# First two pairs of a Winograd MLP: own banks, operand sums formed during the projection before; late squares in PSUM

## The diff under test

Four things are changed. (1) Pairs 0 and 1 get PSUM banks of their own (`banks(p)`), the norm's bank is 5 instead of 7, and the norm's small matmuls move from inside pair 0 to its end and into pair 1. (2) T2 and T4 of a tile are formed, rounded and split in the loop over the tiles of x, as each tile ends, T4 from T2's bank by one further subtraction instead of three; only the last tile's part and T3 are left for after the loop. (3) GpSimd writes two of the four weight sums over raw weights that are spent, in place of slots of the ring, in a new order of its work. (4) In the last group the squares for the next stage's norms go to PSUM banks 0 to 3 (all of the first kind, the second kind for the first six tiles) instead of SBUF, and the next stage's first matmuls wait until the banks are read.

The diff, cut to its core:

```diff
+    IN_BANKS = 6
+
+    def squares(self, n, k):
+
+        if n and k >= self.IN_BANKS:
+            return self.sq[n]
+        return self.c.ps[:, 2 - 2 * n:4 - 2 * n, :].rearrange("p b n -> p (b n)")
+
+    def square(self, act, k, n=0, scale=1.0):
+        if k > 1:
+            act.wait_ge(self.added, 2 * (k - 2) + n + 1)
+        act.activation(self.squares(n, k) if k else self.acc[n], self.c.x[:, k], ACT.Square, scale=scale).then_inc(self.squared, 1)
+
+    def dve_add(self, dve, k):
+        for n in range(2):
+            dve.wait_ge(self.squared, 2 * k + n + 1)
+            if k > 1:
+                dve.wait_ge(self.added, 2 * (k - 2) + n + 1)
+            dve.tensor_tensor(self.acc[n], self.acc[n], self.squares(n, k), ALU.add).then_inc(self.added, 1)
+
+    def banks_free(self, pe):
+
+        pe.wait_ge(self.added, 2 * (self.IN_BANKS - 1))
...
-    SUM1, LO0, SUM2, LO1, SUM4, SUM5, LO2, LO3, LO4, LO5, LO6 = range(1, 12)
+    SUM1, LO0, SUM4, SUM2, LO1, LO2, LO3, LO4, SUM5, LO5, LO6 = range(1, 12)
...
-        return self.pair_pool(g, m // 2) + (self.LO6 if m % 2 else self.LO3)
+        return self.pair_pool(g, m // 2) + (self.LO6 if m % 2 else self.SUM5)
...
-        s1, s2 = self.sum(o + 1), self.sum(o + 2)
+        s2, s3 = a11, a21
         self.wait_loaded(pool, unit + 1)
-        self.sum_into(pool, o + 1, a21, a22, ALU.add, 0)
+        wait(pool, self.used, o + 1 - RING + 1)
+        self.sum_into(pool, self.sum(o + 1), a21, a22, ALU.add, 0)
         self.wait_loaded(pool, unit)
         self.rest(pool, o)
-        self.sum_into(pool, o + 2, s1, a11, ALU.subtract, count + self.SUM1)
-        self.rest(pool, o + 1)
-        self.sum_into(pool, o + 4, a21, a11, ALU.subtract, 0)
-        self.sum_into(pool, o + 5, a12, s2, ALU.subtract, count + self.SUM2)
-        for m in (2, 3, 4, 5, 6):
+        self.sum_into(pool, s3, a21, a11, ALU.subtract, count + self.SUM1)
+        self.sum_into(pool, s2, s3, a22, ALU.add, count + self.SUM4)
+        for m in (1, 2, 3, 4):
+            self.rest(pool, o + m)
+        wait(pool, self.used, o + 5 - RING + 1)
+        self.sum_into(pool, self.sum(o + 5), a12, s2, ALU.subtract, count + self.SUM2)
+        for m in (5, 6):
...
-        self.bank = 7
+        self.bank = 5
...
+    def banks(p):
+
+        return ((0, 1, 3, 6, 2), (4, 1, 0, 3, 7))[p] if p < 2 else (0, 1, 2, 3, 4)
+
+    t2_bank, t3_bank = (6, 7, 5, 4), (6, 7, 6, 7)
...
+                if p == 0:
+                    pe.wait_ge(added, KT - 1)
+                if p > 1:
                     pe.wait_ge(hid_ready, 4 * p - 3)
-                else:
-                    pe.wait_ge(added, KT - 1)
-                s.product(pe, o, ps[:, A], *b11, before=after_split(h_split, 0)).then_inc(s.used, 1)
-                wait(pe, hid_ready, 4 * p - 2)
-                s.product(pe, o + 1, ps[:, E], *t1, before=after_split(t_split, 0)).then_inc(s.used, 1)
+                s.product(pe, o, ps[:, A], *b11, before=after_split(h_split)).then_inc(s.used, 1)
+                if p == 0:
+                    pe.wait_ge(added, KT)
+                if p == 1:
+                    norm.pe_spread(pe, 0)
+                if p > 1:
+                    pe.wait_ge(hid_ready, 4 * p - 2)
+                s.product(pe, o + 1, ps[:, E], *t1, before=after_split(t_split[1])).then_inc(s.used, 1)
+                if p == 1:
+                    norm.pe_spread(pe, 1)
                 pe.wait_ge(xcopied, 3 * p + 1)
-                s.product(pe, o + 2, ps[:, B], *t2_at, start=False, before=after_split(t_split, HK)).then_inc(s.used, 1)
+                s.product(pe, o + 2, ps[:, B], *t2_at, start=False, before=after_split(t_split[2])).then_inc(s.used, 1)
                 s.product(pe, o + 3, ps[:, A], *b21, start=False, before=after_split(h_split, HK)).then_inc(s.used, 1)
+                pe.wait_ge(xadded, 2 * p + 1)
+                s.product(pe, o + 4, ps[:, B], *t3_at, start=False, before=after_split(t_split[3])).then_inc(s.used, 1)
+                s.product(pe, o + 5, ps[:, C], *b22, start=False).then_inc(s.used, 1)
+                pe.wait_ge(xcopied, 3 * p + 3)
+                s.product(pe, o + 6, ps[:, DD], *t4_at, start=False, before=after_split(t_split[4])).then_inc(s.used, 1)
                 if p == 0:
                     norm.pe_columns(pe)
-                pe.wait_ge(xadded, 2 * p + 1)
-                s.product(pe, o + 4, ps[:, B], *t3_at, start=False, before=after_split(t_split, 2 * HK)).then_inc(s.used, 1)
-                if p == 0:
-                    norm.pe_spread(pe, 0)
-                s.product(pe, o + 5, ps[:, C], *b22, start=False).then_inc(s.used, 1)
-                if p == 0:
-                    norm.pe_spread(pe, 1)
-                pe.wait_ge(xcopied, 3 * p + 3)
-                s.product(pe, o + 6, ps[:, DD], *t4_at, start=False, before=after_split(t_split, 3 * HK)).then_inc(s.used, 1)
...
+            late.banks_free(pe)
...
+                if k == KT - 1:
+                    act.wait_ge(s.used, 2 * KT)
+                    round_t4(0)
+                    round_t4(1)
                 act.wait_ge(added, k + 1)
...
+                    j = k - HK
+                    wait(act, t_split[1], HK if j >= 2 else 0)
+                    scaled(2, j, t2_bank[j])
                     act.activation(c.h_hi[:, k], c.x[:, k], ACT.Copy, scale=gain(k)).then_inc(h_rounded, 1)
-                    if k > HK:
-                        round_t2(k - HK - 1)
-                norm.square(act, k)
-            round_t2(HK - 1)
-
-            def seed_u(p):
-
-                act.wait_ge(s.used, s.pair_op(p // 2, p % 2) + 1)
-                wait(act, xadded, 2 * p)
-                act.copy(ps[:, B], ps[:, A]).then_inc(xcopied, 1)
+                    if k == KT - 1:
+                        seed_u(0)
+                    round_t2(j)
+                if k < KT - 1:
+                    norm.square(act, k)
...
+            o, o1 = s.pair_op(0, 0), s.pair_op(0, 1)
+            scaled_t3(0)
+            scaled_t3(1)
+            keep_fifth(0)
             s.round(act, o + 4)
-            keep_fifth(0)
             s.round(act, o + 5)
-            begin_third(0)
-            begin_third(1)
-            for k in range(HK):
-                round_third(k)
-                if k + 2 < HK:
-                    begin_third(k + 2)
+            round_t3(0)
+            round_t3(1)
+            scaled_t3(2)
+            scaled_t3(3)
+            round_t4(2)
+            round_t3(2)
+            round_t3(3)
             s.round(act, o + 6)
-            begin_fourth(0)
-            begin_fourth(1)
-            round_fourth(0)
-            begin_fourth(2)
+            round_t4(3)
             seed_last(0)
+            norm.square(act, KT - 1)
+            for m in (7, 8, 9, 10):
+                s.round(act, o + m)
+            seed_u(1)
             norm.act_keep(act, 0)
-            round_fourth(1)
-            begin_fourth(3)
-            s.round(act, o + 7)
-            round_fourth(2)
-            round_fourth(3)
+            round_hidden(0, 0, 0, 0, banks(0)[0])
+            s.round(act, o1 + 4)
             norm.act_keep(act, 1)
-            s.round(act, o + 8)
-            round_hidden(0, 0, 0, 0, A)
-            s.round(act, o + 9)
-            round_hidden(0, 1, 1, 1, E)
-            round_hidden(0, 2, 0, 1, C)
-            s.round(act, o + 10)
-            round_hidden(0, 3, 1, 0, DD)
+            keep_fifth(1)
+            round_hidden(0, 1, 1, 0, banks(0)[3])
+            s.round(act, o1 + 5)
+            round_hidden(0, 2, 1, 1, banks(0)[4])
+            s.round(act, o1 + 6)
+            round_hidden(0, 3, 0, 1, banks(0)[2])
...
+            def form_t2(j):
+
+                dve.wait_ge(zed[2], j + 1)
+                v.mark(less(j, 1, t2_bank[j]))
                 v.wait(dve)
-
-            def form_t2(k):
-                dve.wait_ge(zed, k + 1)
-                less(k, 1, 6 + k % 2)
-                less(k, 0, 6 + k % 2)
-                dve.sem_inc(formed, 1)
-
-            def form_t3(k):
-                dve.wait_ge(zed, HK + k + 1)
-                less(k, 1, 5 + k % 2)
-                dve.sem_inc(formed, 1)
-
-            def form_t4(k):
-                dve.wait_ge(zed, 2 * HK + k + 1)
-                less(k, 1, 5 + k % 2)
-                less(k, 0, 5 + k % 2)
-                less(HK + k, 0, 5 + k % 2)
-                dve.sem_inc(formed, 1)
-
-            def split_t(t, n, k, bank):
-                dve.wait_ge(t_rounded, HK * n + k + 1)
-                dve.tensor_tensor(t[1][:, k], ps[:, bank], t[0][:, k].bitcast(F32), ALU.subtract).then_inc(t_split, 1)
+                less(j, 0, t2_bank[j]).then_inc(formed[2], 1)
+
+            def form_t3(j):
+
+                dve.wait_ge(zed[3], j + 1)
+                less(j, 1, t3_bank[j]).then_inc(formed[3], 1)
+
+            def form_t4(j):
+
+                dve.wait_ge(t_split[2], j + 1)
+                less(HK + j, 0, t2_bank[j]).then_inc(formed[4], 1)
...
```

(238 more changed lines are left out.)

1 line of the change is left out of this document (removed).

## The program it belongs to

```python
def first_block(x, mem, ...):
    ...
        x = x + memory_cross_attention(...)          # ends in o @ w_xo
        hm = rms_norm(x, norm_mlp[i])
        x = x + jnp.square(jax.nn.relu(hm @ w_up[i])) @ w_down[i]
    return rms_norm(x, norm_final)                   # and a second block follows, which begins with a norm and a projection

x: (1, 1024, 1024) f32, w_up: (1024, 4096), w_down: (4096, 1024), w_xo: (1024, 1024)
```

## The kernel as it stood

| | value |
|---|---|
| device time, median of 3 | 3022.47 us (3020.5 to 3024.03) |
| profiled execution, its own time | 3024.37 us |
| span of the profile | 3022.5 us |
| mean granted TensorE clock | 0.985 |
| TensorE matmul busy | 2888.2 us, 96% |
| TensorE weight load busy | 2302.7 us, 76% |
| VectorE busy | 1465.6 us, 48% |
| ScalarE busy | 910.8 us, 30% |
| GpSimd busy | 1096.6 us, 36% |
| DMA | 258.30 MB, mean 85 GB/s |

### Its profile

How to read it: one execution, slowest core, us unless ns; L and a number is a source line. 1 busy time by engine, 2 the same in 40 slices (tenths; PEclk the granted TensorE clock), 3 DMA queues, 4 the chain that set the end, 5 groups by cost and what they waited for, 6 DMA issues and landing times. The chain is left out here.

```text
span 3022.5 us, 48151 instructions
## 1 busy us (share of the span) xinstructions
PE 2888.2 (96%) x20106; PEld 2302.7 (76%) x20106; DVE 1465.6 (48%) x1683; ACT 910.8 (30%) x1368; POOL 1096.6 (36%) x749
## 2 busy tenths in 40 slices
PE   7999788999999999999999999999999899989999
PEld 6777677778878866778888888777877677866677
DVE  6564442423465434543333333777678433357561
ACT  5433232321001123422222222433233332357410
POOL 1331222444335421334445444212121443435552
PEclk9999899999999999999999999999999999999999
DMA  6233333442041111111111111122323534321143
GB/s 209 83 128 117 89 96 85 122 135 71 28 156 53 56 42 43 35 42 56 56 56 51 55 49 49 29 70 77 98 91 96 173 100 133 111 87 64 60 138 127
DMA packets 308554, 258.30 MB, mean 85 GB/s; under 512 B 46754, under 2 KB 269145, under 8 KB 308362
## 3 DMA queue, kind: packets, MB, share of 16 engines
q1 hardware_dynamic: 308106, 255.47, 27.8%
q10 hardware_dynamic: 256, 0.07, 0.0%
HBM read 191.79 MB, written 63.31 MB: 84 GB/s over the span
## 5 line engine op out<-in xcount | busy, mean ns | idle before, releaser
L280 PE MATMUL ps<-h_hi,w_hi 128*128 128x512 f32 x1584 | 511.3, 404 | 5.7 <-POOL w_lo L177 3.7
L280 PE MATMUL ps<-h_lo,w_hi 128*128 128x512 f32 x1584 | 490.2, 391 | 0.0
L280 PE MATMUL ps<-h_hi,w_lo 128*128 128x512 f32 x1584 | 489.7, 390 | 0.0
L161 POOL TENSOR_TENSOR w_hi<-w_raw,ones 128x1024 fp32r<-128x1024 f32 x90 | 220.5, 2450 | 566.0 <-PE ps L280 394.0
L280 PEld LDWEIGHTS ps<-h_hi,w_hi 128*128 128x128 f32 x1584 | 296.3, 189 | 96.6 <-issue 34.4
L280 PEld LDWEIGHTS ps<-h_hi,w_lo 128*128 128x128 f32 x1584 | 298.3, 188 | 63.4
L280 PEld LDWEIGHTS ps<-h_lo,w_hi 128*128 128x128 f32 x1584 | 298.2, 188 | 63.4
L793 POOL TENSOR_TENSOR op_lo<-w_raw,op_hi 128x512 fp32r<-128x512 f32 x128 | 165.6, 1297 | 272.0 <-ACT op_hi L782 271.5
L164 POOL TENSOR_TENSOR w_lo<-w_raw,w_hi 128x1024 fp32r<-128x1024 f32 x90 | 233.0, 2589 | 7.1
L1300 DVE TENSOR_TENSOR x_t<-x_t,ps 128x512 f32<-128x512 f32 x128 | 87.6, 686 | 223.2 <-PE ps L832 207.3
L177 POOL TENSOR_TENSOR w_lo<-w_raw,w_hi 128x1024 fp32r<-128x1024 f32 x30 | 73.2, 2440 | 303.6 <-ACT w_hi L172 303.6
(11 more groups left out here) (571 smaller groups left out, 5523.5 us busy)
## 6 DMA issues: line engine op xcount, KB each, us to landing
w_raw<-in_w_in_dram SPq DMA_DIRECT2D x91, 512.0 KB, 4.7
w_raw<-in_w_up_dram SPq DMA_DIRECT2D x32, 512.0 KB, 4.0
w_raw<-in_w_down_dram SPq DMA_DIRECT2D x32, 512.0 KB, 3.4
kv_raw<-in_w_kv_dram SPq DMA_DIRECT2D x16, 512.0 KB, 5.8
mix_gates<-mix_sig SPq DMA_DIRECT2D x16, 512.0 KB, 3.0
mix_gate_b<-mix_gates SPq DMA_DIRECT2D x32, 256.0 KB, 4.0
mix_gates<-w_raw SPq DMA_DIRECT2D x16, 512.0 KB, 2.8
x_in<-in_x_dram SPq DMA_DIRECT2D x8, 512.0 KB, 8.5
```

The source lines that it names most:

```text
L161: pool.tensor_tensor(c.w_hi[:, s], c.w_raw[:, s], c.ones[:].unsqueeze(1).broadcast_to([P, KT, P]), ALU.mult).then_inc(c.w_rounded, 1)
L280: last = pe.matmul(o, w[:, s, k], a[:, k - offset, (half + h) * width:(half + h + 1) * width], start=(k == kts[0] and w is c.w_hi and a is ...
```

## A guess before measuring

TensorE was taken to bound the kernel, and these stages except at their two ends. Gains of about 12.5 us in the first pairs and 3.5 us at the other end sum to 16 us, giving 3006.5 us, range 3001.5 to 3013.0.

## On the chip

The edit saved 0.71% of the run time.

The kernel after took 3002.04 us (median of 4, 2995.39 to 3005.6) against 3022.43 us before (median of 4, 3020.5 to 3024.03): ratio 0.9929, 95% interval 0.9917 to 0.9941, some 21 us less (17.8 to 25.1 by the interval): 0.7%, small but clear of the scatter. The profiled execution took 3002.73 us, its span is 3001.0 us, 21.5 us under the span before, and its mean granted TensorE clock 0.989 (0.985 before).

What follows compares the result with a forecast made beforehand.

Steps and rivals of the forecast that it cites:

- 12.5 us there: First two pairs of the MLP: gain of about 12.5 us from removing most of TensorE's lost time.
- both terms: First two pairs: about 16.5 us lost before, in waits and lower clock; 4 to 5 us of it would stay.
- The two short waits forecast: Pair 0, before and in the fifth product: one or two short waits, 4 to 5 us with the clock they cost.
- The term for the late squares: End of the MLP: squares in PSUM keep VectorE's additions short and remove TensorE's wait; gain about 3.5 us.
- The short new wait on the banks: End of the MLP: a shorter wait on the banks of the early matmuls may come, 0.5 to 1 us.
- The step that failed: Middle of the MLP: TensorE busy 79.89 of 80 us, so shortening other engines' work gains nothing.
- The strongest way to the other side: GpSimd's new order makes each of 16 pairs wait 1 us for weights, about 3023 us; slower 0.04.

## Afterwards

### Why the prediction was right at the two ends and missed the middle

The main cause of the measured gain is that TensorE hardly waits any more in the first two pairs of the MLP, and its clock stays up: 13.2 of some 21 us. The trace gives 10.6 us idle and 4.7 us of lower clock there before, 15.3 us lost, against 2.3 us idle and no lower clock after. Early and cheaper T4 is what the gain cannot do without: with T4 alone formed late again, from three subtractions instead of one, the stretch took 12.3 us more, nearly all of the 13.2 us. With pair 1 put back on the banks of pair 0, and the norm with it, it took 6.7 us more. Each is what its lack costs in the new kernel, and they are not shares of the 13.2 us. T2 and the copy of bank A into B, for which TensorE waited longest before (3.68 us, and 13 matmuls at the lower clock behind it), were not put back alone, so their part stays open; so does what of T4 is its early place and what its fewer subtractions.

The prediction worked out 12.5 us there, as 16.5 us lost before less 4 to 5 us that would stay. The mechanism was right, but both terms were too large (15.3 and 2.3 us measured), and that the difference came so near is partly luck: the two errors point opposite ways.

The two short waits forecast before and in the fifth product came, 0.91 and 1.40 us, for the reason given: ScalarE rounds T3 behind the fourth weight sum and waited 2.71 us for it. Together they are 2.3 us and below the 4 to 5 us set down: the clock, whose fall was counted in, did not fall behind them.

The term for the late squares, 3.5 us, measured 3.54 us, and 3.6 us with that part alone on the kernel before. The short new wait on the banks, put at 0.5 to 1 us, took 0.73 us.

The step that failed is that in the middle of the MLP "whatever shortens other engines' work there gains nothing", read from TensorE being busy 79.89 of 80 us with 352 matmuls, taken as 0.227 us each. Seven groups there became 0.61 us shorter each, 4.3 us, all but about 1 us of the difference between the 16 us forecast and the some 21 us measured. Before, GpSimd formed the fourth weight sum, which waits for the end of a pair's first product, ahead of the low part of the third product's weights, and each pair's third product began 0.3 us late. With that order alone put back in the new kernel the period of a group went from 81.60 to 82.25 us. The busy time could not show it, as matmuls overlap (0.39 us each, 0.227 us from start to start), and the count of 352 was taken for that of a full TensorE. It holds some two matmuls cut by the window's edges; at the pace of the new kernel, 81.60 us for the 360 matmuls of a group, the same window is counted as 355.

The strongest way to the other side was the same part of the change with the wrong sign: that GpSimd's new order would cost 1 us a pair. It costs once, in the first pair, where the fourth sum comes late for ScalarE: in the new kernel with the fourth sum first again the first pairs were 2.0 us shorter, and with only the new weight sums on the old kernel they were 4.3 us longer, in a trace whose clock fell more than before, and the total stayed the same (ratio 0.9995, 0.9986 to 1.0005). In the other pairs it gains 0.3 us each, as nothing there waits for that sum until four products later.

The time that the ratio gives, 3001.0 us from 3022.4, lies 0.5 us under the range that began at 3001.5; the median of the runs, 3002.04 us, lies in it. Without the missed 4.3 us it would have been some 3005 us, near the 3006.5 us forecast.

### What to carry to other kernels

A busy share of overlapping matmuls near 100% does not say that the engine is fully fed: count its instructions in a window, or compare starts around each change of operand, and a delay of 0.3 us that repeats in every tile turns up. When an in-order engine prepares operands, put what is needed first ahead of whatever has to wait for a slot, and look at who else, in its own fixed order, stands behind the item that was moved back: here one reordering gave 4.3 us in the steady state and took 2 us at the start in the new kernel, some 4 us in the old one. At a joint between stages, form operands as their inputs end and give the first tiles banks of their own, for a wait of 2 to 4 us there costs its length and can cost the clock behind it (4.7 us of 15.3 lost before).

### What the runs showed of the hardware that was not expected

The cost of waits at a joint depends on how they fall. In the kernel before a wait of 3.68 us was followed by 13 matmuls at some 0.43 us from start to start instead of 0.23, the lower of the two clock levels, 1.2 and not 2.4 GHz; in the kernel after, waits of 0.91 and 1.40 us, 2 us apart, left the granted clock at 1.00. Length alone does not decide it: in the kernel before, the six matmuls of T4 behind a wait of 1.94 us and eight small ones of the norm went at the lower level, and those behind a later one of 2.29 us at the full one. The same code of pairs 0 and 1 took 62.58 us with a granted clock of 0.91 in one kernel and 63.70 us with 0.86 in another, so differences of 1 us in such a stretch mean nothing while its clock falls. Two additions of 128x1024 squares with both operands in SBUF took 6.74 us beside GpSimd's splitting of weights, and 2.34 us with one operand in PSUM.
